# Taking the inverse norm of the keys per token and spreading it with TensorE, with a new tile order for pair 5 and new filling shares for pairs 6 and 7

### What does this kernel compute?

```python
kk = (k * k_k).astype(f32).reshape(B, T, H, N)            # H = 16 heads, N = 64
kk = kk / jnp.maximum(jnp.sqrt(jnp.sum(kk * kk, axis=-1, keepdims=True)), 1e-12)
...
def step(S, inp):
    r_t, w_t, k_t, v_t, kk_t, a_t = inp
    sa = jnp.einsum('bhij,bhj->bhi', S, -kk_t)
    S = S * w_t[:, :, None, :] + sa[..., None] * (kk_t * a_t)[:, :, None, :] + v_t[..., None] * k_t[:, :, None, :]
    return S, jnp.einsum('bhij,bhj->bhi', S, r_t)
```

### Which lines change?

Four things. The sum of squares of the keys is taken with the tokens on the partitions (128 tokens x 4 blocks x 2 heads = 128x8) instead of being spread over 128x512; square root, maximum and reciprocal work on those 128x8, and eight TensorE products against the identity spread the result to 128x512. The step is split over an earlier and a later place (`prep_inverse`, `prep_spread`, `prep_norm`). In the phase of pair 5 the tiles come in the order r, gate, v, k with a weave of their own, k takes v's bank, and LATE_SLOT is the end of k. Pairs 6 and 7 get shares of their own for the filling, with 8.0 in place of 3.2 at the base.

```diff
--- before.py
+++ after.py
@@ -134,6 +134,8 @@
         if p in BA_PAIRS:
             phases[p].append(_wm("ba", BA_PAIRS.index(p), PAIRS))
         phases[p] += r
+        if p + 2 == PAIRS - 1:
+            phases[p] = r + phases[p][1:2] + values + keys
     early = [_wm("bp", j, EARLY_PAIRS) for j in range(NG)]
     phases[PAIRS - 1] += early[:1]
     phases["end"] = early[1:]
@@ -152,18 +154,13 @@
 TILE_AT = {(t.name, t.index): m for m, t in enumerate(TILES)}
 
 WOVEN = {("v", "gate", "k", "r"): "vggvgggkgggkrr", ("v", "gate", "k", "ba", "r"): "vggvgggkgggkbbbbrr",
-         ("q", "k", "r"): "qqqqkqqqqkrr", ("low", "k"): "lklk", ("q", "v"): "qqqqvqqqqv", ("q", "r"): "qqqrqqqrqq"}
-
-
-LAST_WEAVE = "vgvgkkgrrggggg"
+         ("r", "gate", "v", "k"): "rgrvvgkkgggggg", ("q", "k", "r"): "qqqqkqqqqkrr", ("low", "k"): "lklk", ("q", "v"): "qqqqvqqqqv", ("q", "r"): "qqqrqqqrqq"}
 
 
 def _stream(tiles):
 
     order = [(TILE_AT[t.name, t.index], s) for t in tiles for s in range(t.slots)]
     weave = WOVEN.get(tuple(t.name for t in tiles))
-    if tiles[0] == _rwkv_tiles(PAIRS - 1)[1]:
-        weave = LAST_WEAVE
     if weave is None:
         return order
     queues = {t.name[0]: iter(order[sum(x.slots for x in tiles[:i]):]) for i, t in enumerate(tiles)}
@@ -177,7 +174,7 @@
 
 TILE_DONE = [SLOT_AT[m, t.slots - 1] + 1 for m, t in enumerate(TILES)]
 N_SLOTS = len(SLOTS)
-LATE_SLOT = TILE_DONE[TILE_AT["r", PAIRS - 1]]
+LATE_SLOT = TILE_DONE[TILE_AT["k", PAIRS - 1]]
 BB_SLOT = FIRST_SLOT[TILE_AT["bb", 0]]
 LAST_PAIR_SLOT, END_SLOT = SLOT_AT[STREAM[PAIRS - 1][0]], SLOT_AT[STREAM["end"][0]]
 
@@ -200,8 +197,8 @@
     spare = {TILE_AT["dg", 0]: 2, TILE_AT["dg", 1]: 3, TILE_AT["katt", 0]: 4, TILE_AT["vatt", 0]: 5}
     for m in [m for m, t in enumerate(TILES) if t.name != "fd"]:
         b = spare.get(m, sum(x not in spare for x in bank) % 2)
-        if m == TILE_AT["r", PAIRS - 1]:
-            b = bank[TILE_AT["k", PAIRS - 1]]
+        if m == TILE_AT["k", PAIRS - 1]:
+            b = bank[TILE_AT["v", PAIRS - 1]]
         bank[m], before[m], last[b] = b, last.get(b), m
     return bank, before
 
@@ -251,6 +248,8 @@
 
 
 LEVEL_SHARES = {"level_a": (2.3, 2.1, 2.1, 2.3), "level_b": (2.3, 2.1, 3.0, 2.3)}
+LAST_SHARES = {"tok": (0.7,), "gram": (3.1, 3.1), "spread": (3.4,), "base": (8.0,),
+               "level_a": (2.0, 1.6, 1.6, 2.6), "level_b": (1.6, 1.6, 2.4, 1.6)}
 PAIR_SHARES = {"tok": (0.7,), "gram": (3.1, 3.1), "spread": (2.6,), "base": (3.2,), **LEVEL_SHARES}
 END_SHARES = {"dev": (1.0,), "link": (0.7, 0.7, 0.9) * NB, "y": (2.0,)}
 
@@ -261,7 +260,7 @@
     def __init__(self, phase, step):
         self.steps, self.step, self.at = STEPS[phase], step, 0
         self.due, self.spent = 0.0, 0.0
-        self.shares = {"end": END_SHARES}.get(phase, PAIR_SHARES if phase in range(PAIRS) else {})
+        self.shares = {"end": END_SHARES, PAIRS - 2: LAST_SHARES, PAIRS - 1: LAST_SHARES}.get(phase, PAIR_SHARES if phase in range(PAIRS) else {})
         self.unit = sum(s.cost for s in self.steps) / max(sum(map(sum, self.shares.values())), 1.0)
 
     def __call__(self, place, time=0):
@@ -401,6 +400,7 @@
     zn, qown = [b[:, 0:T_SEQ] for b in zn_qown], [b[:, T_SEQ:T_SEQ + OWN] for b in zn_qown]
     a_own, bonus_in = rw("a_own", [OWN]), rw("bonus_in", [OWN])
     bonus, gbuf = ([rw(f"{n}{s}", [OWN]) for s in range(3)] for n in ("bonus", "gbuf"))
+    kn_col = rw("kn_col", [NB, 2])
     middle, carry = rw("middle", [NB]), [rw(f"carry{s}", [NB]) for s in range(3)]
     by_pair(1)
     spread = Yt[:].rearrange("p u n -> p (u n)")[:, 0:UNITS * BASE * BASE].rearrange(
@@ -493,6 +493,7 @@
         decay_done, decay_read, iclr_done, iclr_read = (
             sem("decay_done"), sem("decay_read"), sem("iclr_done"), sem("iclr_read"))
         ksq_ready, kn_done, kn_read = sem("ksq_ready"), sem("kn_done"), sem("kn_read")
+        kn_inverse, kn_spread, norm_read = sem("kn_inverse"), sem("kn_spread"), sem("norm_read")
         gateup_done, gateup_read = sem("gateup_done"), sem("gateup_read")
         cum_ready, exps_ready, prep_ready = sem("cum_ready"), sem("exps_ready"), sem("prep_ready")
         bonus_ready, bonus_done, bonus_read = sem("bonus_ready"), sem("bonus_done"), sem("bonus_read")
@@ -725,7 +726,7 @@
 
             def prep_root(p):
                 act.wait_ge(kn_done, p + 1)
-                A.activation(bvec[:], R[4][:], ACT.Sqrt).then_inc(kn_read, 1)
+                A.activation(kn_col[:].rearrange("p t e -> p (t e)"), R[4][:, 0:2 * NB], ACT.Sqrt).then_inc(kn_read, 1)
 
             def prep_exps(p):
                 act.wait_ge(cum_ready, p + 1)
@@ -1040,14 +1041,19 @@
                 V.scalar_tensor_tensor(kmod[:], kmod[:], 1.0, kbuf[p % 2][:], ADD, MUL)
                 fence()
 
+            def prep_inverse(p):
+
+                dve.wait_ge(kn_read, p + 1)
+                V.tensor_scalar(kn_col[:], kn_col[:], 1e-12, None, MAX)
+                fence()
+                V.reciprocal(kn_col[:], kn_col[:])
+                V.drain().then_inc(kn_inverse, 1)
+
             def prep_norm(p):
 
-                dve.wait_ge(kn_read, p + 1)
-                V.tensor_scalar(bvec[:], bvec[:], 1e-12, None, MAX)
-                fence()
-                V.reciprocal(bvec[:], bvec[:])
-                fence()
-                V.scalar_tensor_tensor(bvec[:], kbuf[p % 2][:], cp[:, p, C_KK:C_KK + 1], bvec[:], MUL, MUL)
+                dve.wait_ge(kn_spread, p + 1)
+                V.scalar_tensor_tensor(bvec[:], kbuf[p % 2][:], cp[:, p, C_KK:C_KK + 1], R[4][:], MUL, MUL
+                                       ).then_inc(norm_read, 1)
                 fence()
 
             def prep_decayed(p):
@@ -1117,7 +1123,9 @@
             prep_sums(0)
             prep_key(0)
             Fill("query_a", step).rest()
+            prep_inverse(0)
             Fill("query_b", step).rest()
+            prep_norm(0)
 
 
             dve.wait_ge(mask_loaded, 32)
@@ -1142,7 +1150,6 @@
             V.tensor_tensor(probs[:], probs[:], rowinv[:].unsqueeze(2).to_broadcast([P, UNITS_ATT, KEYS]), MUL)
             V.drain().then_inc(probs_ready, 1)
             Fill("softmax", step).rest()
-            prep_norm(0)
             prep_decayed(0)
             prep_own(0)
             prep_bonus(0)
@@ -1248,6 +1255,8 @@
                     at = p * (LEVELS - BASE_LEVELS) + level - BASE_LEVELS
                     if p and level == BASE_LEVELS + 2:
                         chain_state(p - 1, 2)
+                    if more and level == BASE_LEVELS + 1:
+                        prep_inverse(p + 1)
                     if more:
                         (prep_sums, prep_key, prep_norm, prep_decayed)[level - BASE_LEVELS](p + 1)
                     if p >= 2 and more and level == BASE_LEVELS + 1:
@@ -1426,10 +1435,21 @@
                 pe.wait_ge(decay_read, p + 1)
                 pe.wait_ge(iclr_read, p + 1)
                 pe.wait_ge(ksq_ready, p + 1)
-                PE.matmul(R[4][:], head_ones, ksq[:], start=True, stop=True).then_inc(kn_done, 1)
+                for t in range(NB):
+                    done = PE.matmul(R[4][:, 2 * t:2 * t + 2], blk(ksq, t),
+                                     head_ones.rearrange("p (e n) -> p e n", e=2)[:, :, 0], start=True, stop=True)
+                done.then_inc(kn_done, 1)
+
+            def prep_spread(p):
+                pe.wait_ge(kn_inverse, p + 1)
+                for t in range(NB):
+                    for e in range(2):
+                        done = PE.matmul(blk(R[4], t)[heads[e]], kn_col[:, t, e:e + 1].to_broadcast([P, HD]), ident,
+                                         start=True, stop=True)
+                done.then_inc(kn_spread, 1)
 
             def prep_gate(p):
-                pe.wait_ge(kn_read, p + 1)
+                pe.wait_ge(norm_read, p + 1)
                 for i in range(2):
                     for half in heads:
                         done = PE.matmul(R[4][half, 0:OWN], ups[p % 2][:, 1 + i, half], low_gate[i][:], start=(i == 0),
@@ -1464,6 +1484,7 @@
             Fill("query_a", step).rest()
             prep_norm(0)
             Fill("query_b", step).rest()
+            prep_spread(0)
             pe.wait_ge(low_gate_ready, 1)
             prep_gate(0)
 
@@ -1685,6 +1706,8 @@
                                 done = PE.matmul(bank[diag, u * QUARTER:(u + 1) * QUARTER], Yt[diag, u, diag],
                                                  W1[diag, u, 0:QUARTER], start=True, stop=True)
                     done.then_inc(p2_done, 1)
+                    if more and level == BASE_LEVELS + 1:
+                        prep_spread(p + 1)
                     if p:
                         chain_part(p - 1, 5 + 2 * (level - BASE_LEVELS))
                     fill("level_b", level - BASE_LEVELS)
```

### What did one profiled run look like?

One profiled execution on the slowest core, in us unless ns is written; L12 is line 12 of the kernel. 1 busy time (PEld: TensorE's weight loads), 2 busy tenths in 40 slices (PEclk: granted clock), 3 DMA queues, 4 the chain that ended last, 5 costly groups with the idle time before them and its releaser, 6 DMA issues.

```text
span 1050.5 us, 17911 instructions; the slowest of 8 cores (1036.3 to 1050.5 us)
## 1 busy us (share of the span) xinstructions
PE 887.6 (84%) x7602; PEld 470.2 (45%) x7602; DVE 410.9 (39%) x780; ACT 261.2 (25%) x498; POOL 72.6 (7%) x34
## 2 busy tenths in 40 slices
PE   4999988999999999999788899877676776676666
PEld 3865756767566666666464543211121111111112
DVE  6730577877666656577667322000000000000002
ACT  6512423243433434341542411000000000000011
POOL 0002111111112011110000000000000000000000
PEclk9999999999999999999989999999999999999999
DMA  9777581255445554732999899999999999999994
GB/s 270 233 248 226 156 248 41 61 149 142 141 149 143 167 173 132 207 109 84 324 315 342 239 337 317 343 317 324 333 320 339 321 335 323 322 337 323 336 325 172
DMA packets 72384, 255.34 MB, mean 243 GB/s; under 512 B 8304, under 2 KB 9584, under 8 KB 72304
## 3 DMA queue, kind: packets, MB, share of 16 engines
q1 hardware_dynamic: 72304, 254.19, 76.3%
HBM read 253.63 MB, written 0.52 MB: 242 GB/s over the span
## 4 chain that ended last, share of the span: by engine, by line
PE 47%; DMA 38%; DVE 8%; ACT 2%; DVEq 1%; issue 1%; POOL 1%; SPq 1%
DMA raw<-w_slots 37%; PE bank L1337 12%; PE bank L1352 6%; PE bank L1354 5%; PE bank L1353 4%; PE bank L1347 3%; DMA X<-xT 1%; PE bank L1685 1%; PE bank L1657 1%; PE bank L1372 1%; POOL wlo L660 1%; PE bank L1533 1%; DVEq L914 1%; PE bank L1647 1%; PE bank L1520 1%
## 5 line engine op out<-in xcount | busy, mean ns | idle before, releaser
L1337 PE MATMUL bank<-raw,H 128*64 128x512 f32 x704 | 189.6, 636 | 69.3 <-DMA raw<-w_slots 67.3
L1352 PE MATMUL bank<-H,whi 128*128 128x512 f32 x272 | 117.9, 433 | 19.6 <-DVE wlo L920 13.4
L1337 PEld LDWEIGHTS bank<-raw,H 128*64 128x64 f32 x704 | 39.9, 138 | 206.7 <-DMA raw<-w_slots 162.1
L1330 PE MATMUL bank<-raw,G 128*64 128x512 f32 x352 | 94.5, 616 | 38.8 <-DMA raw<-w_slots 38.5
L667 ACT ACTIVATE token_major<-bank 128x512 f32<-128x512 f32 x38 | 22.7, 597 | 365.1 <-PE bank L1337 365.1
L1354 PE MATMUL bank<-H,wlo 128*128 128x512 f32 x272 | 108.8, 400 | 0.0
L1353 PE MATMUL bank<-H,whi 128*128 128x512 f32 x272 | 108.8, 400 | 0.0
L660 POOL TENSOR_TENSOR wlo<-raw,whi 128x1024 fp32r<-128x1024 f32 x30 | 72.4, 2413 | 395.0 <-ACT whi L667 395.0
L996 DVE TENSOR_TENSOR gate_n<-bank,rstd 128x256 f32<-128x256 f32 x11 | 4.7, 424 | 230.8 <-PE bank L1372 230.7
L1337 PE MATMUL bank<-raw,H_own 128*64 128x512 f32 x320 | 78.3, 605 | 0.0
L1352 PEld LDWEIGHTS bank<-H,whi 128*128 128x128 f32 x272 | 52.3, 192 | 50.9 <-issue 32.6
(11 more groups left out here) (246 smaller groups left out, 1129.5 us busy)
## 6 DMA issues: line engine op xcount, KB each, us to landing
raw<-w_slots SPq DMA_DIRECT2D x470, 512.0 KB, 18.6
X<-xT SPq DMA_DIRECT2D x8, 512.0 KB, 11.1
ups<-w_ups SPq DMA_DIRECT2D x8, 192.0 KB, 7.9
cst<-consts SPq DMA_DIRECT2D x1, 512.0 KB, 13.4
resid<-x_own SPq DMA_DIRECT2D x1, 512.0 KB, 17.3
out<-M SPq DMA_DIRECT2D x2, 256.0 KB, 2.1
mask_stage<-mask_f SPq DMA_DIRECT2D x1, 224.0 KB, 4.9
att_const<-att_cst SPq DMA_DIRECT2D x1, 104.0 KB, 5.3
```

Source lines behind the costliest of these rows:

```text
L1330: return PE.matmul(down_acc[c][heads[e], :], G2[t.index % 2][:, k, :], columns, start=t.index == 0 and k < 2, stop=t.index == NF - 1 and k ...
L1337: return PE.matmul(dense[BANK[s.tile]][heads[k_at % 2], :], tokens, columns, start=k_at < 2, stop=k_at >= t.slots * WM_K - 2)
L1352: PE.matmul(bank[:], hi, H[:, s.k, 0, :], start=s.tile_start, stop=False)
```

### How long did it take before?

| | before |
|---|---|
| time, median of 3 runs | 1046.82 us (1046.16 to 1108.85) |
| profiled execution, its own time | 1052.23 us |
| its span on the slowest core (core 2) | 1050.5 us |
| spans of the eight cores | 1036.3 to 1050.5 us |
| TensorE busy | 887.6 us (84%) |
| VectorE busy | 410.9 us (39%) |
| ScalarE busy | 261.2 us (25%) |
| GpSimd busy | 72.6 us (7%) |
| weights and inputs read | 253.63 MB, mean 243 GB/s |
| chain that ended last | TensorE 47%, DMA 38%, VectorE 8%, ScalarE 2% |

### What happened to the run time?

New time over old: 1.0125, so slower.

The changed kernel takes 1058.24 us (median of 4 runs, 1055.42 to 1060.97), the kernel before 1046.49 us (median of 4): a ratio of 1.0125, 95% interval [1.0111, 1.0140]. By the ratio it is slower by about 13 us; 1043.5 us was forecast, with a range up to 1049.5.

The account below looks back on a forecast made before the run. TensorE bounds pairs 0 to 5, then the weight stream with one pause; +5 - 3 - 3.4 - 2 - 1.5 ends pair 7 about 5 us sooner, the ring opens +2 us, leaving about 3 us to win: 1043.5 us, range 1038.5 to 1049.5.

Parts of the forecast that it names:

- TensorE bounds the kernel until the ring of weight buffers grows, then the stream: Pairs 0 to 5: TensorE limits with six weight buffers; after the last r product, 491.5 us, weights stream at full rate.
- The added products: Each pair's norm: four products on 128x128 weights and eight half-width replace one of 1.05 us; 0.95 us more, 5 in all.
- The opening of the ring: End of pair 5, where more weight buffers become free: 5 us later by added products, 3 us sooner by order, net +2.
- The new order of pair 5: End of pair 5: r no longer waits behind the reciprocal and the key's read, so the larger ring opens 3 us sooner.
- Pair 6 gives 3.4 us back with the reciprocal: Pair 6: the 3.35 us reciprocal lies on the chain and becomes tiny, giving 3.4 us back.
- perhaps 2 us more by a shorter wait ahead of a stretch at half clock: Pair 6: idle before the stretch of 540 to 550 us, granted 0.51 of the clock, shrinks, worth perhaps 2 us.
- the sum: End of pair 7: +5 - 3 - 3.4 - 2 - 1.5, about 5 us sooner.
- The filling moved to the base: Base of pairs 6 and 7: filling moved there uses idle time and wins 1 to 2 us.
- The pause of the stream: 580 to 590 us, ring full until pair 7 finishes: 4 us lost; the end follows pair 7 up to about 5 us.
- The other way that was named: Strongest rival: extra products cost over 1 us per pair, ring opens 7 us later, 1050 us; over 2% slower: chance 0.02.

### Why was the prediction wrong?

The main cause first: the loss of 13 us has two parts. The new norm alone costs 7 us (the kernel before with it takes 1053.32 us, ratio 1.0070 [1.0047, 1.0093]), most of it in pair 0, where TensorE now waits 3.41 us for VectorE. On top come about 6 us from TensorE's clock in pair 7, which stands at half for some 31 us on three of eight cores while the weight stream waits; with 16 products without use put there the clock stayed up on all cores and the changed kernel fell from 1058.24 to 1051.74 us (1.0125 to 1.0067).

- **TensorE bounds the kernel until the ring of weight buffers grows, then the stream.** This was right: after the change TensorE is busy 98.82 of 100 us from 200 to 300 us, and the DMA share is about 1.0 behind the opening, but for the pause in pair 7.
- **The added products cost 0.95 us per pair, 5 us in all.** This was right: the two groups of products take 1.05 and 1.09 us where one of 1.05 us stood, and from pair 1 to pair 5 the pairs come 0.6 us further apart each (246.4 us for four pairs, 244.0 before). With the norm in pairs 1 to 7 alone the ring opens 4.5 us later than before.
- **The opening of the ring, from which the weights stream at full rate, moves by +5 - 3 = +2 us.** This step failed. Measured: from 484.6 to 495.6 us, +11 us. Beside the products two things make that up. A term was left out: pair 0. Its gate product writes the bank with the spread norm and now waits 3.41 us for VectorE to read it, and the clock falls at that wait; pair 0 starts 4.7 us later. With pair 0 left on the old norm it starts at 157.6 us against 157.3 before, and the ring opens 4.9 us sooner than with the norm in all pairs. The other is the order, next.
- **The new order of pair 5 opens the ring 3 us sooner.** This failed too, in its sign: the long k tile now ends last. Counted from the start of pair 0 the ring opens after 327.3 us before, 331.9 us with the norm alone and 333.6 us with all of the change, so the order adds some 2 us. In the time this can't be told from the scatter (1.0081 with norm and order, 1.0070 with the norm alone).
- **Pair 6 gives 3.4 us back with the reciprocal, and perhaps 2 us more by a shorter wait ahead of a stretch at half clock.** Right in kind, short in size: the way from pair 6's base to pair 7's shrinks from 45.6 to 41.6 us with the norm alone, 4.0 us where the two terms make 5.4, and to 40.8 us with all of the change. The two terms were not parted. Pair 7's base starts at 557.2 us against 553.8 before, where the sum had pair 7 end some 5 us sooner.
- **The filling moved to the base wins 1 to 2 us.** This failed. The shares put back in the changed kernel give 1.0081 in place of 1.0125; alone in the kernel before they cost 1.0022 [1.0005, 1.0039]. With them TensorE waits 1.4 to 1.8 us within the first level of pair 7, where it waited 0.6 us at most before, and two or three of eight cores stand at half clock through the levels of pair 7. Since the chip's time is that of its slowest core, a fall on one core in eight is enough. The slowest core's span lies 11.0 us above the mean of the eight after the change, 4.4 us before, and 6.3 us with the 16 products without use.
- **The pause of the stream holds 5 us, so a later opening costs little beyond what passes that.** Where the clock comes back up this held. With the norm in pairs 1 to 7 alone the ring opens 4.5 us later and the mean span of the cores is 1.0 us longer than before; with the norm in all pairs it opens 9.4 us later and the mean span is 5.4 us longer. In the changed kernel the pause (the DMA share that is missing from 1 between 548 and 608 us) shrinks from 4 to 8 us to 1 to 4 us on five cores. On the three others it grows to 10 to 18 us, which the prediction did not allow for.
- **The other way that was named, 1050 us by an opening 7 us later,** had the right direction and the wrong reason: not dearer products but pair 0 and the order made the opening 11 us late, and pair 7's clock was not in it.

That most of the norm's 7 us is pair 0's rests on the mean spans and on the traces. The times agree (1.0070 with the norm in all pairs, 1.0023 [0.9973, 1.0072] without pair 0), but those intervals overlap, and pair 0 put back on the old norm in the full change measured 1.0100 [1.0026, 1.0174].

What is not explained: why three cores stay at half clock. All eight fall for a short while around the start of pair 7's levels (granted 0.83 or 0.84 from 560 to 570 us), and TensorE waits 1.79 us for the blocks that VectorE turns on core 2 as on core 0; five cores are back at full clock soon, three only after some 31 us. Neither the shares nor that wait are needed for it: with the old shares TensorE has no wait at that place on the cores that stay at half clock, one of eight with the new norm alone and two with the change without the shares.

### What carries over to other kernels?

An operation moved from a slack engine to the full one is paid for as long as that engine is the limit: the added products opened the ring 4.5 us later, and a pause further on took most of it back. A bank that changes hands once more is a wait at each place where it is used: look at the first use as well as at the loop, since the stage ahead of a loop has another order of work. Where a pause of the stream covers an engine, ask on all cores how long the pause can be when the clock of that engine falls, because the slowest core sets the time. Filling that covers waits does two things, it uses idle time and it bears on the granted clock, and moving it away from the small products can cost more than it won.

### What did the runs show of the hardware?

The granted clock of TensorE stayed at 0.50 while its record shows it busy 10.00 of 10 us (core 0, both rows from 580 to 600 us; at half clock for some 31 us in all), so a busy record is no proof of a full clock. The Trainium skill, "TensorE: Matmul & The Clock Gate", Part 1, says that the throttled clock is the default and that activity releases it. The fall on core 0, in a wait of 1.8 us within the first level of pair 7, agrees with that; the 31 us show that being busy by the record did not release it here. With the 16 products added the same stretch shows 1.00 on every core.

The stream of one core goes faster while its neighbour pauses: from 590 to 600 us cores 1, 2 and 4 move 412, 415 and 400 GB/s, while cores 0, 3 and 5 move 64, 58 and 156 GB/s; cores 6 and 7, which both stream, move 307 and 300. Behind 650 us every core moves 330 to 333 GB/s. The DMA share hardly shows it: 1.03 on core 2 at 415 GB/s, 1.00 at 330. Cores 1 and 2 ended at 1032.5 and 1033.4 us, sooner than any core of the kernel before in its profiled execution (1036.3 us), while the kernel as a whole became slower; that the faster stream is the reason was not tested.
